# Each pick's expert row fetched as two half rows, by two gathers into buffers of their own

**Trace summary.** How to read it: one execution, slowest core, us unless ns; L and a number is a source line. 1 busy time by engine, 2 the same in 40 slices (tenths; PEclk the granted TensorE clock), 3 DMA queues, 4 the chain that set the end, 5 groups by cost and what they waited for, 6 DMA issues and landing times.

```text
span 852.8 us, 6336 instructions; the slowest of 8 cores (817.3 to 852.8 us)
## 1 busy us (share of the span) xinstructions
PE 677.7 (79%) x2052; PEld 340.4 (40%) x2052; DVE 521.9 (61%) x1076; ACT 164.0 (19%) x389; POOL 188.8 (22%) x175
## 2 busy tenths in 40 slices
PE   3888989999999999999716868676687767739765
PEld 3835744444444467654503333242333323313221
DVE  5667773999995134421548566584856749476444
ACT  2043302100001235531212011020200202010001
POOL 1023110000000001200041534425253342625320
PEclk9998998888888999999958998989899898988998
DMA  8999673124213860027389999999999999999993
GB/s 233 317 332 336 211 237 115 50 99 148 98 50 81 288 198 1 1 78 229 138 263 340 335 338 337 334 331 336 338 334 314 337 339 340 332 328 340 336 339 136
DMA packets 28403, 206.08 MB, mean 242 GB/s; under 512 B 3665, under 2 KB 3665, under 8 KB 6865
## 3 DMA queue, kind: packets, MB, share of 16 engines
q0 software_dynamic: 21312, 153.63, 53.9%
q1 hardware_dynamic: 7056, 52.04, 18.8%
q10 hardware_dynamic: 2, 0.02, 0.0%
HBM read 205.14 MB, written 0.52 MB: 241 GB/s over the span
## 4 chain that ended last, share of the span: by engine, by line
PE 49%; DMA 30%; DVE 14%; issue 4%; ACT 2%; POOL 2%; SPq 0%; DVEq 0%; ACTq 0%
PE ps L634 13%; DMA kv_room<-in_experts,eid 11%; PE ps L370 8%; PE ps L441 8%; DMA h_room<-in_experts,eid 7%; DMA ada_room<-in_experts,eid 5%; PE ps L336 4%; DMA ring<-in_w_ada_cols 3%; DMA ring<-in_w_small 2%; PE ps L581 2%; PE ps L562 2%; PE ps L516 2%; PE ps L499 1%; PE ps L418 1%; PE ps L470 1%
## 5 line engine op out<-in xcount | busy, mean ns | idle before, releaser
L634 PE MATMUL ps<-kv_room,h_room 128*128 128x512 f32 x256 | 127.4, 637 | 43.2 <-DVE h_room L1119 43.2
L634 PE MATMUL ps<-h_room 128*128 128x512 f32 x208 | 109.0, 662 | 62.1 <-DVE h_room L1119 62.1
L1127 DVE CUSTOM_DVE_ANT_0 sig<-kv_room,later 128x1024 f32<-128x1024 f32 x64 | 78.3, 1224 | 67.7 <-DMA kv_room<-in_experts,eid 67.6
L1127 DVE CUSTOM_DVE_ANT_0 sig<-h_room,later 128x1024 f32<-128x1024 f32 x52 | 63.7, 1224 | 67.9 <-DMA h_room<-in_experts,eid 67.8
L1195 POOL DMA_INDIRECT h_room<-in_experts,eid x52 | 61.4, 1181 | 165.3 <-PE ps L634 98.5
L634 PEld LDWEIGHTS ps<-kv_room,h_room 128*128 128x128 f32 x256 | 48.9, 202 | 121.4 <-DVE h_room L1119 73.4
L1195 POOL DMA_INDIRECT kv_room<-in_experts,eid x64 | 74.8, 1169 | 97.3 <-PE ps L634 94.5
L634 PEld LDWEIGHTS ps<-h_room 128*128 128x128 f32 x208 | 40.3, 207 | 126.6 <-DVE h_room L1119 88.3
L832 ACT ACTIVATE h_room<-h_room 128x1 f32<-128x1 f32 x128 | 26.0, 203 | 312.4 <-DVE h_room L1127 312.4
L370 PE MATMUL ps<-h_room,ring 128*128 128x512 f32 x128 | 67.8, 701 | 1.2 <-ACT kv_room L708 0.8
L441 PE MATMUL ps<-ring,h_room 128*128 128x512 f32 x128 | 67.4, 699 | 0.0
(11 more groups left out here) (206 smaller groups left out, 814.5 us busy)
## 6 DMA issues: line engine op xcount, KB each, us to landing
ada_room<-in_w_ada_rest POOLq DMA_DIRECT2D x16, 1024.0 KB, 6.3
ring<-in_w_gate SPq DMA_DIRECT2D x4, 2048.0 KB, 12.0
ring<-in_w_query SPq DMA_DIRECT2D x4, 2048.0 KB, 9.9
ring<-in_w_ada_cols SPq DMA_DIRECT2D x3, 2048.0 KB, 19.9
h_room<-in_xT SPq DMA_DIRECT2D x16, 256.0 KB, 18.4
ring<-in_w_up SPq DMA_DIRECT2D x2, 2048.0 KB, 10.9
ring<-in_w_out SPq DMA_DIRECT2D x2, 2048.0 KB, 9.7
ring<-in_w_ada_cols SPq DMA_DIRECT2D x2, 1024.0 KB, 12.5
```

The costliest lines, as they stand in the source:

```text
L634: last = pe.matmul(bank(half), diag[j % DIAGS], rows[j % ROWBUFS][:, D + half * HALF:D + (half + 1) * HALF], start=(j == 0), stop=(j == NP ...
L1127: dve.tensor_tensor_reduce(prod[j % 2], rows[j % ROWBUFS][:, 0:D], h2, 1.0, 0.0, ALU.mult, ALU.add, dots[:, j:j + 1]).then_inc(sem("dot_do ...
```

**Old kernel.**

| | us |
|---|---|
| median of 3 runs | 851.73 |
| lowest and highest | 846.76, 852.52 |
| the profiled execution, span of its slowest core | 852.8 |
| spans of its 8 cores | 817.3 to 852.8 |

**Task.**

```python
x = x + gate1 * rmsnorm(token_mixer(h, ...), g_post_mix)
h = rmsnorm(x, g_pre_ffn) * (1 + scale2) + shift2

def peer_ffn(h):                       # 8 heads, 128 x 128 keys, 16 picks for each head
    s = einsum('nhpd,hpkd->nhpk', q, sub_keys)
    sv, si = top_k(s, 16)              # per head and side
    top_s, top_p = top_k(sv[0] + sv[1] of all 16 x 16 pairs, 16)
    eid = si[0] * 128 + si[1] at top_p
    g = softmax(top_s)
    a = einsum('cd,chkd->chk', h, expert_in[eid])
    return einsum('chk,chkd->cd', g * gelu(a), expert_out[eid])
x = x + gate2 * rmsnorm(peer_ffn(h), g_post_ffn)
```

**Patch.** The table is read as 32,768 half rows of 4 KB. `eid` becomes two lists, `2 * eid` and `2 * eid + 1`. Each pick is fetched by two gathers: the `in` half into one of 8 buffers that `dot_done` frees, the `out` half into one of 12 that `y_done` frees. The 20 half-row buffers take the same bytes as the 10 of before. POOL issues the `in` gather three picks ahead of the `out` gather. PE now waits for the `out` half itself. Besides, the transposed tokens are loaded by 8 transfers of 512 KB instead of 16 of 256 KB, and a small tile of constants shrinks.

```diff
@@ -42,7 +42,8 @@
 NPICK = PH * PK
 HPC = 1
 NROUTE = PH // HPC
-ROWBUFS = 10
+IN_BUFS, OUT_BUFS = 8, 12
+LEAD = 3
 DIAGS = 4
 SCORES_FIRST = 2
 ROUTE_AFTER = 4
@@ -131,12 +132,12 @@
     q_room = sbuf("q_room", 6 * HALF)
     later = sbuf("later", D)
     consts_sb = sbuf("consts_sb", sum(CONST_COLS.values()))
-    small = sbuf("small_sb", 640)
+    small = sbuf("small_sb", 512)
     pos_i = sbuf("pos_i", NT + 1, I32)
     idx = sbuf("idx", HPC * 2 * PK, U32)
     topp = sbuf("topp", HPC * PK, U32)
     part = sbuf("part", 2 * HPC * PK, U32)
-    eid = sbuf("eid", NPICK, U32)
+    eid = [sbuf(f"eid{n}", NPICK, U32) for n in range(2)]
     ps = stack.enter_context(nc.psum_tensor("ps", [P, 8, HALF], F32))
     bank = lambda b: ps[:, b, :]
     two = lambda b: ps[:, b:b + 2, :].rearrange("p h c -> p (h c)")
@@ -176,7 +177,9 @@
     soft, m = ([hr(6 * D + (2 * n + u) * HALF, HALF) for u in range(2)] for n in range(2))
     a = [q_room[:, u * HALF:(u + 1) * HALF] for u in range(2)]
 
-    rows = [hr(u * 2 * D, 2 * D) for u in range(4)] + [kv(u * 2 * D, 2 * D) for u in (0, 1, 2, 4, 5)] + [ada_room[:, 0:2 * D]]
+    slots = [hr(u * D, D) for u in range(8)] + [kv(u * D, D) for u in (0, 1, 2, 3, 4, 5, 8, 9, 10, 11)] + [
+        ada_room[:, u * D:(u + 1) * D] for u in range(2)]
+    in_rows, out_rows = slots[:IN_BUFS], slots[IN_BUFS:]
     g_rows = [ada_room[:, n * D:(n + 1) * D] for n in range(3)]
     keysT = kv(6 * D, 2 * D).rearrange("p (r k) -> p r k", r=2 * PH)
     s_all = ada_room[:, 2 * D:4 * D].rearrange("p (c r k) -> p c r k", c=NROUTE, r=2 * HPC)
@@ -270,8 +273,9 @@
                 chunk(C_ADA + n, I["w_ada_cols"][n])
             chunk(C_QIX, I["w_qix"])
             def tokens(half):
-                for k in range(KC):
-                    sp.dma_start(of_half(half, k), I["xT"][half, k]).then_inc(sem(f"x_in{half}_{k}"), 16)
+                for k in range(0, KC, 2):
+                    sp.dma_start(hT[:, k:k + 2, half * HALF:(half + 1) * HALF],
+                                 I["xT"][half, k:k + 2].rearrange("k p t -> p k t")).then_inc(sem(f"x_in{half}_{k // 2}"), 16)
 
             tokens(0)
             chunk(C_QSB, I["w_qsb"])
@@ -630,8 +634,9 @@
                 if r == ROUTE_AFTER and c + SCORES_FIRST < NROUTE:
                     scores(c + SCORES_FIRST)
                 pe.wait_ge(sem("diag_done"), j + 1)
+                pe.wait_ge(sem(f"out_row_in{j % OUT_BUFS}"), 16 * (j // OUT_BUFS + 1))
                 for half in range(2):
-                    last = pe.matmul(bank(half), diag[j % DIAGS], rows[j % ROWBUFS][:, D + half * HALF:D + (half + 1) * HALF],
+                    last = pe.matmul(bank(half), diag[j % DIAGS], in_halves(out_rows[j % OUT_BUFS])[half],
                                      start=(j == 0), stop=(j == NPICK - 1))
                     if j == NPICK - 1:
                         last.then_inc(sem("y_half_done"), 1)
@@ -674,7 +679,7 @@
             def squares(half):
                 for k in range(KC):
                     i = half * KC + k
-                    act.wait_ge(sem(f"x_in{half}_{k}"), 16)
+                    act.wait_ge(sem(f"x_in{half}_{k // 2}"), 16)
                     if i >= SQ_BUFS:
                         act.wait_ge(sem("sq_used"), i - SQ_BUFS + 1)
                     act.activation(sq[i % SQ_BUFS], of_half(half, k), ACT.Square).then_inc(sem("sq_ready"), 1)
@@ -1103,8 +1108,10 @@
                     order(dve.tensor_tensor(hot, hot, idxf[:, :, b, :].unsqueeze(2).broadcast_to(square), ALU.mult))
                     order(dve.tensor_reduce(dst, hot, AX.X, ALU.add))
                 picks = slice(c * HPC * PK, (c + 1) * HPC * PK)
-                dve.scalar_tensor_tensor(eid[:, picks].rearrange("p (h k) -> p h k", h=HPC), e1, float(NK), e2, ALU.mult,
-                                         ALU.add).then_inc(sem("eid_ready"), 1)
+                order(dve.scalar_tensor_tensor(e1, e1, float(NK), e2, ALU.mult, ALU.add))
+                for n in range(2):
+                    dve.tensor_scalar(eid[n][:, picks].rearrange("p (h k) -> p h k", h=HPC), e1, 2.0, float(n), ALU.mult,
+                                      ALU.add).then_inc(sem("eid_ready"), 1)
                 dve.wait_ge(sem("ex_ready"), c + 1)
                 order(dve.tensor_reduce(tot[:, 0], ex, AX.X, ALU.add))
                 order(dve.reciprocal(tot[:, 1], tot[:, 0]))
@@ -1121,10 +1128,10 @@
 
             route(0)
             for j in range(NPICK):
-                dve.wait_ge(sem(f"row_in{j % ROWBUFS}"), 16 * (j // ROWBUFS + 1))
+                dve.wait_ge(sem(f"in_row_in{j % IN_BUFS}"), 16 * (j // IN_BUFS + 1))
                 if j >= 2:
                     dve.wait_ge(sem("dot_done"), j - 1)
-                dve.tensor_tensor_reduce(prod[j % 2], rows[j % ROWBUFS][:, 0:D], h2, 1.0, 0.0, ALU.mult, ALU.add,
+                dve.tensor_tensor_reduce(prod[j % 2], in_rows[j % IN_BUFS], h2, 1.0, 0.0, ALU.mult, ALU.add,
                                          dots[:, j:j + 1]).then_inc(sem("dot_done"), 1)
                 if j:
                     weigh(j - 1)
@@ -1187,14 +1194,32 @@
                 pool.wait_ge(sem(f"sb_done{hb}"), NT)
             pool.dma_start(kv(6 * D, 2 * D), I["keysT"]).then_inc(sem("keys_in"), 16)
 
+            half_rows = I["experts"].rearrange("e (s d) -> (e s) d", s=2)
+
+            def fetch_in(j):
+
+                if j % (HPC * PK) == 0:
+                    pool.wait_ge(sem("eid_ready"), 2 * (j // (HPC * PK) + 1))
+                if j >= IN_BUFS:
+                    pool.wait_ge(sem("dot_done"), j - IN_BUFS + 1)
+                pool.indirect_dma_start(in_rows[j % IN_BUFS], None, half_rows,
+                                        bass.IndirectOffsetOnAxis(ap=eid[0][:, j:j + 1], axis=0)).then_inc(
+                    sem(f"in_row_in{j % IN_BUFS}"), 16)
+
+            def fetch_out(j):
+
+                if j >= OUT_BUFS:
+                    pool.wait_ge(sem("y_done"), j - OUT_BUFS + 1)
+                pool.indirect_dma_start(out_rows[j % OUT_BUFS], None, half_rows,
+                                        bass.IndirectOffsetOnAxis(ap=eid[1][:, j:j + 1], axis=0)).then_inc(
+                    sem(f"out_row_in{j % OUT_BUFS}"), 16)
+
+            for j in range(LEAD):
+                fetch_in(j)
             for j in range(NPICK):
-                if j % (HPC * PK) == 0:
-                    pool.wait_ge(sem("eid_ready"), j // (HPC * PK) + 1)
-                if j >= ROWBUFS:
-                    pool.wait_ge(sem("y_done"), j - ROWBUFS + 1)
-                pool.indirect_dma_start(rows[j % ROWBUFS], None, I["experts"],
-                                        bass.IndirectOffsetOnAxis(ap=eid[:, j:j + 1], axis=0)).then_inc(
-                    sem(f"row_in{j % ROWBUFS}"), 16)
+                if j + LEAD < NPICK:
+                    fetch_in(j + LEAD)
+                fetch_out(j)
 
 
 # ---- launch: each core gets every eighth token as its own; its results are every eighth row of the output ----
```

**Effect.** The kernel now needs 3.8% more time.

| | before | after |
|---|---|---|
| median of 5 runs, us | 847.79 | 881.99 |
| lowest and highest, us | 846.76, 852.52 | 881.01, 895.32 |
| the profiled execution, slowest core, us | 852.8 | 879.7 |
| spans of its 8 cores, us | 817.3 to 852.8 | 847.7 to 879.7 |

The change makes the kernel slower: ratio 1.038, interval 1.034 to 1.042, or 34 us by the medians of all runs. The ratio leaves out executions in which one group of four cores (0 to 3 or 4 to 7) was over 1% longer than the other at a lower granted clock, three of the five after. The prediction had 862 us with a range up to 880.

What follows compares the result with a forecast made beforehand. The core's own DMA engines, busy 0.99 of the gather stage at 336 GB/s, were taken as the bound. 852 us plus 12 for smaller packets minus 2 for the tail gave 862 us, range 847 to 880.

Steps and rivals of the forecast that it cites:

- the price of the packets: Gather stage: the same bytes in twice the packets, estimated at 12 us more, half of the 25 us upper estimate.
- my upper estimate of 24 ns: Most a packet could cost, from the token stage at 20 to 60 us; at that price the gathers cost 25 us more.
- slack inside the gather stage: POOL, DVE and PE have slack; POOL needs 2.9 us for a pick against 3.1 us of DMA and just keeps up.
- A second term: Gather stage: earlier freeing of buffers or an earlier dot product buys nothing while the DMA queue stays full.
- The rival I named: Gather stage: if contention made POOL's pick 3.3 us, POOL would become the limit, near 878 us; no separate chance given.
- The tail: End of the kernel: with the dot done early, the last matmuls follow the last half row at once, 2 us less.

**Why the prediction was wrong.**

- **What was right: slower, and the price of the packets.** I put 12 us on moving the same 134 MB in 4 KB instead of 8 KB packets. With all searches ahead of the picks, where the DMA engines stay full, the rate was 337 to 339 GB/s with whole rows and 329 or 330 with half rows, which is 397 against 408 us: 11 us. The packet records give nearly the same: the usual 8 KB packet takes 309 ns and a 4 KB packet 159, so two halves take 9 ns more than the whole, 9 us for 1,024 of them. Halving every second pick alone cost 6.5 us.
- **But it was sized from the wrong rows.** I took it from 20 to 60 us, where tokens come in 2 KB packets at 326 GB/s. With half rows fetched into the old buffers and the token loads unchanged, on another chip, that stretch moved 331 to 341 GB/s on the eight cores, so its loss was not the packets' price; that half of my upper estimate of 24 ns came close is luck. The trace of before had the price: its 2 KB packets took 84 ns each, four of them 27 ns more than one of 8 KB, 9 ns for each packet more.
- **The step that failed: the sum ended there.** I wrote that POOL, VectorE and TensorE all have slack inside the gather stage, and let doubled gathers cost nothing as long as POOL kept up. POOL does keep up. But with two gathers for each 3.1 us pick, hand-offs between and within the engines of four cores (from the end of one step to the start of the step that waits for it; 0.04 us before) take up to 3.3 us in this run and up to 4.0 in others; the scores' copy waits 15 us a head instead of 5.6, the search for the next head's picks is late, no buffer is freed meanwhile, and the DMA queue runs dry (DMA share 0.90 in 40 us; 0.52 in a bad 20 us with half rows alone). **The main cause of the measured loss is the second gather for each pick.** It is shown by one edit on the kernel before: a second, tiny gather for each pick, with whole rows and 8 KB packets kept, costs 32.4 us. In its profiled execution only the cores with long hand-offs lose time in the gather stage, from the first gather to the last landing: 418 to 447 us, against 406 to 408 on the others and 404 to 408 before.
- **A second term was put at nothing: the lead,** that is, each `in` half fetched three picks ahead of its `out` half. I wrote that an earlier dot product buys nothing; here it also costs. On cores 0 to 3, which have no long hand-off, a head's score copy waits 12.4 us after the change instead of 5.6, and the gather stage grew from 406 us on average to 419 (425 on a second chip). With half rows alone, without a lead, it was 415 there and the copy waited 5.6 us. So of the growth of the gather stage some 9 to 11 us are the packets, 4 to 10 what the change has beyond half rows (the lead, by the longer wait), as far as cores without long hand-offs tell, and 14 to 15 on average over cores 4 to 7 the long hand-offs (434 against 419 us; 439 against 425 on the second chip, 449 on its slowest core). How the lead and the hand-offs share the loss on the slowest core is not separated by any run.
- **The rival I named had about the right time and the wrong mechanism.** I gave 878 us for POOL as the limit. With POOL kept busy some 2.4 of every 3.1 us by one gather and arithmetic, the kernel lost 3 us. What hurts is gathers, not POOL's time.
- **The tail got shorter, but not on the slowest core.** I subtracted 2 us because only matmuls would be left after the last `out` half. From the end of the last row's packets to the end of the span it was 12.4 to 13.4 us before and is 10.2 to 10.8 on seven cores after. On the slowest, core 5, it is 16.8. The last `out` halves come with no `in` halves between them, faster than TensorE takes them, so they queue on it. On core 3, where the hand-offs are as before, the chain ends so (14 matmuls are three and a half picks):

```profile
810.58 23.94 DMA kv_room<-in_experts,eid
834.52 0.14 issue
834.65 6.26 PE ps L639 x14
```

  On core 5 the queue is longer: 31 matmuls in one row, from 856.2 to 872.4 us.
- **What bounds the stage was named too narrowly.** I said the core's own DMA engines. The steady rate of about 337 GB/s on each core is a share: with half rows alone, cores 6 and 7 moved 218 and 370 GB/s at 720 to 740 us, then 380 and 178. The HBM page of the Trainium skill (HBM Reference, "Specifications (TRN2)") says that two cores share one memory domain, about 358 GB/s each when both stream and about 425 for a core alone; the trace agrees with the sharing, at 337 each and up to 380 for one. It did not change the sum.
- **The explanations I went into the experiments with fell too.** Half rows alone, without lead or buffers of their own, lost 42 us (887.3 against 845.5), and taking the longer wait out of the changed kernel's search left it 33 us over the kernel before. I had counted on the lead; the slowest core loses as much without it.

Open is which part of a gather slows the hand-offs (its issue by POOL or its completions, for instance), why four cores at a time, and where between 1.5 gathers for a 3.1 us pick (no long hand-off) and 2 (many) it sets in. A rival that no run tests is the recording itself. Each gather adds 16 semaphore updates, and on the cores with long hand-offs the traces lack many records of such updates: after the change 6,877 or 6,878 stand on each of cores 0 to 3 and 4,718 to 5,589 on cores 4 to 7; with the small second gather 6,991 to 6,993 on cores 4 to 7 and 4,211 to 4,872 on cores 0 to 3. With every second pick halved a few are lacking too (5,300 to 5,865 on cores 4 to 7, 5,989 to 5,991 on the others) and no hand-off is long. That points at the updates or at the recording of them, and no run shows whether the hand-offs would be as long without the recording.

**What to carry to other kernels.**

Count gathers, not only bytes and packets: in a stage where each fetch already keeps the DMA engines full, splitting it in two buys no bandwidth, and here it cost 3.8%, most of it through engines that had slack. Look on every core for the small dependent steps that run beside the gathers: if their gaps grow while their own durations stay, the loss is in the hand-offs, and neither the busy shares nor the undisturbed cores will show it. When buffers are freed behind such a chain, keep the gathers few. Compare stages on cores that are disturbed and cores that are not: what both show is one cause, what only one group shows is another.

**What the runs showed of the hardware that I had not expected.**

- A quarter to a third of the hand-offs within VectorE, 0.04 us before, take 0.2 to 4.0 us on one group of four cores once each core issues two gathers in about 3.1 us (50 of 196 in the change, 62 of 196 with half rows alone, 67 of 182 with the small second gather); with 1.5 gathers, or one gather and 0.88 us of arithmetic, none does. It was cores 4 to 7 in the profiles of the change and of half rows alone, and cores 0 to 3 in that of the small second gather. All of this was seen with the recording on.
- Gathers of 8 KB rows into 64 partitions at a time run at 222 to 240 GB/s, against 337 for 128 partitions, and the kernel takes 1.228 times as long.
- A half-row gather costs POOL nearly as much as a whole-row one: 1.08 to 1.15 us against 1.17 to 1.18.
- Cores 6 and 7 trade bandwidth: one runs at 370 or 380 GB/s while the other has too little to fetch (218 and 178).
